# The last expert's slot for the dead residual rows in sixteen eight-row transfers instead of one, in a decode step with a 32-expert layer

## The chip, the cores and the metric

The kernel runs on one core of a Trainium2 chip. The metric is the device time of one execution in microseconds (us); before the change the median of three runs is 1077.85 us (1077.54 to 1078.44).

## The reference

One inference step of a decoder layer on 264 token rows (256 prompt rows and 8 sample rows, 1024 wide, float32): two token mixers, then a top-4-of-32 expert layer, then a gated per-layer embedding and a final norm. Nearly all of the weights belong to the experts:

```python
NE, D, FF = 32, 1024, 1024
def moe(x, w_r, b_r, w1, b1, w2, b2):
    xt = x.reshape(B * T, D)
    logits = xt @ w_r + b_r
    top_v, top_i = lax.top_k(logits, 4)
    gw = softmax(top_v)
    combine = sum(one_hot(top_i, 32) * gw[..., None], axis=1)
    out = zeros_like(xt)
    for e in range(32):
        hdn = xt @ w1[e] + b1[e]
        gate = minimum(hdn[:, :FF], 7.0)
        up = clip(hdn[:, FF:], -7.0, 7.0)
        act = (up + 1.0) * gate * sigmoid(1.702 * gate)
        out = out + combine[:, e:e + 1] * (act @ w2[e] + b2[e])
    return out
```

## The kernel before

The mixers come first, with their own weights (w_in, w_out). Then the experts are worked off one after another, in steps; a step takes up to 64 rows that chose its expert, gathers them, multiplies by w1 (8 MB) and w2 (4 MB), and scatters the result back. Should an expert have more than 64 rows, the steps go round the experts again; in the profiled run 32 steps are seen, one per expert.

The weights pass through a ring of five areas of 4 MB (tile `ring`). A step uses three quads: two for w1 and one for w2; quad j of step r lies in area (3r + j) mod 5. A quad has four slots of 1 MB, and in a slot each of the 128 partitions holds 8 KB. All transfers are issued by the SP engine (SyncE), in the order of its program: `refill` (L449) waits until TensorE has freed enough slots (`slots_free`, which TensorE raises at L1594 and L1629), and then issues the quad for five quads later, whole (4 MB, 128 rows of 32 KB) or in two halves (2 MB, 128 rows of 16 KB), by `load_quad` (L402, L416). The loops at L461 to L463 refill for the first period of five steps, the hardware loop at L464 for the periods behind it, and L468 to L470 for the last two steps. Then the four loads of w_pg for the tail follow.

The last expert's second w1 quad has its fourth slot elsewhere: the residual rows `h[:, 0:2, :]` (8 KB in each of 128 partitions) are dead once the rows have been cut into parts and the steps are counted. `load_ahead` (L396) fills that place with the slot's 1 MB, in one transfer of 128 rows of 8 KB from L351 that stands ahead of all refills of this part; TensorE waits for it at L1584, just before the last eight w1 matmuls of the last step, which read `ahead` in place of the ring.

TensorE's order in a step (L1536): 64 matmuls on w1 at L1590, the scatter of the step before (L1497, L1524), turning the activations, the gather for the next step (L1478), 32 matmuls on w2 at L1626.

```python
def load_ahead(e):
    src = a["w1"][0][bass.ds(e, 1)][:, FOUR * (W1_QUADS - 1) * P:FOUR * W1_QUADS * P, :].rearrange(
        "e (p q) n -> p (e q n)", q=FOUR)
    load(ahead, src[:, (FOUR - 1) * FF2:FOUR * FF2], ahead_in)
```

Of the kernel before, what the change touches and what calls it, by code (L numbers as in the profile page):

```python
# [1 line left out]

# [10 lines left out]
P = 128  # L13
# [9 lines left out]
def decode_step(nc, a, out):  # L23
# [4 lines left out]
    NE, FF2 = a["w1"].shape[1], a["w1"].shape[3]  # L28
# [23 lines left out]
    AREAS, FOUR, QUADS, W1_QUADS = 5, 4, SLOTS // 4, W1_SLOTS // 4  # L52
    PERIOD = AREAS
    LAST = NE % PERIOD
# [17 lines left out]
    EMBED_BLOCK = 3  # L72
    WARM_UP = 7
    IDLE_BANKS, EARLY_SLOT = ((4, 5), (7, 6)), 4
    TURN_AT = 2
    PARTS = 3

    with ExitStack() as ctx:
# [21 lines left out]
        def sem(name):  # L100
            return ctx.enter_context(nc.semaphore(name))
# [81 lines left out]
        ahead = h[:, 0:2, :].rearrange("p t d -> p (t d)")  # L183
# [18 lines left out]
        ahead_in = sem("ahead_in")  # L202
# [130 lines left out]
        def in_halves(g):  # L333

            return g % QUADS >= W1_QUADS or g in HALVES_AT_FIRST
# [13 lines left out]
        def _(sp):  # L349
            def load(dst, src, s, single_elements=False):  # L350
                sp.dma_start(dst, src, allow_slow_non_contiguous=single_elements).then_inc(s, 16)  # L351
# [18 lines left out]
            for dst, name in ((wab, "w_a"), (wxb, "w_x")):  # L370
                src = a[name][0].rearrange("(b q) i j -> q i b j", q=2)
# [21 lines left out]
                    load(b1_parts[NE * part:NE * (part + 1), q * HALF:(q + 1) * HALF],  # L393
                         b1_cut[NE * q:NE * (q + 1), part, :], b1_placed)

            def load_ahead(e):  # L396

                src = a["w1"][0][bass.ds(e, 1)][:, FOUR * (W1_QUADS - 1) * P:FOUR * W1_QUADS * P, :].rearrange(
                    "e (p q) n -> p (e q n)", q=FOUR)
                load(ahead, src[:, (FOUR - 1) * FF2:FOUR * FF2], ahead_in)  # L400

            def load_quad(r, j, e, part=None, without_ahead=False):  # L402

                s = (QUADS * r + j) % AREAS
                if j < W1_QUADS:
                    src = a["w1"][0][bass.ds(e, 1)][:, FOUR * j * P:FOUR * (j + 1) * P, :].rearrange(
                        "e (p q) n -> p (e q n)", q=FOUR)
                    dst = area[s]
                    if part is not None:
                        cols = slice(2 * part * FF2, (2 * part + (1 if without_ahead else 2)) * FF2)  # L410
                        dst, src = dst[:, cols], src[:, cols]
                else:
                    src = a["w2"][0][bass.ds(e, 1)][:, FOUR * part * P:FOUR * (part + 1) * P, :].rearrange(
                        "e (p q) n -> p (e q n)", q=FOUR)
                    dst = area[s][:, 2 * part * FF2:2 * (part + 1) * FF2]
                sp.dma_start(dst, src).then_inc(whole_in[s] if part is None else half_in[s][part], 16)  # L416
# [26 lines left out]
            load_quad(1, 1, 1, 1)  # L443
            sp.wait_ge(steps_ready, 1)
            blocks = sp.value_load(n_steps[0:1, 2:3], min_val=BLOCKS[0] - 1, max_val=BLOCKS[-1] - 1)
            load_ahead((blocks * PERIOD + (NE + PERIOD + LAST - 1)) % NE)

            def refill(earlier, more, r, j, parts, last=False):  # L449

                s, g = (QUADS * r + j) % AREAS, QUADS * (PERIOD * more + r) + j - AREAS
                e = (earlier * PERIOD + (PERIOD * more + r)) % NE
                if parts == 1:
                    sp.wait_ge(slots_free, earlier * (PERIOD * SLOTS) + (FOUR * g + FOUR))
                    load_quad(r, j, e)
                else:
                    for part in range(2):
                        sp.wait_ge(slots_free, earlier * (PERIOD * SLOTS) + (FOUR * g + 2 * part + 2))
                        load_quad(r, j, e, part, last and (j, part) == (W1_QUADS - 1, 1))

            for r in range(1, PERIOD):  # L461
                for j in range(2 if r == 1 else 0, QUADS):
                    refill(0, 0, r, j, 2 if in_halves(QUADS * r + j) else 1)  # L463
            with sp.Fori(0, blocks) as i:  # L464
                for r in range(PERIOD):
                    for j in range(QUADS):
                        refill(i, 1, r, j, 1 if j < W1_QUADS else 2)
# [751 lines left out]
        def _(pe):  # L1219
# [284 lines left out]
            def samples_in():  # L1504

                for b in range(KD):
                    c = SAMPLES_AT + b * NS
                    ins = pe.transpose(bank[2][:, c:c + NS], h[0:NS, 2, b * P:(b + 1) * P], ident[0:NS, 0:NS])
                ins.then_inc(turned, 1)

            def turn_first_wpick():

                pe.wait_ge(wpick_ready, 1)
                for t, rows in TILES:
                    ins = pe.transpose(bank[2][:, t * P:t * P + rows], wpick[0:rows, t, :], ident[0:rows, 0:rows])
                ins.then_inc(wpick_turned, 1)
# [19 lines left out]
            def step(period, phase, tail=False):  # L1536
# [34 lines left out]
                for k in range(W1_SLOTS):  # L1571
                    if started and k == EARLY_SLOT:
                        pe.wait_ge(steps_ready, 1)
                        samples_in()
                        turn_first_wpick()
                    in_pieces = in_halves(QUADS * i + k // FOUR) if type(i) is int else tail
                    if k % (2 if in_pieces else FOUR) == 0:
                        filled(k // FOUR, (k % FOUR) // 2)
                    if k % 2 == 0:
                        s = (QUADS * phase + k // FOUR) % AREAS  # L1580
                        pair = area[s][:, (k % FOUR) * FF2:(k % FOUR + 2) * FF2]
                    w = pair[:, (k % 2) * FF2:(k % 2 + 1) * FF2]
                    if tail and phase == LAST - 1 and k == W1_SLOTS - 1:
                        pe.wait_ge(ahead_in, 16)  # L1584
                        w = ahead
                    for part in range(2):
                        for m in range(2):
                            r = slice(CAP * m, CAP * (m + 1))
                            c = part * FF + m * HALF
                            ins = pe.matmul(bank[part][r, :], xgT[:, (k % FOUR) * W1_QUADS + k // FOUR, :], w[:, c:c + HALF],  # L1590
                                            start=False, stop=(k == W1_SLOTS - 1), skip_group_check=True)
                        if part == 0 and k == W1_SLOTS - 1:
                            ins.then_inc(gate_made, 1)
                    ins.then_inc(slots_free, 1)  # L1594
# [21 lines left out]
                for j in range(W2_SLOTS):  # L1616
                    if j == TURN_AT and not (tail and phase == LAST - 1):
                        turn_gathered(i + 1)
# [15 lines left out]
            blocks = pe.value_load(n_steps[0:1, 1:2], min_val=BLOCKS[0], max_val=BLOCKS[-1])  # L1634
# [167 lines left out]
```

## Time and profile before

| | |
|---|---|
| median of three runs | 1077.85 us (1077.54 to 1078.44) |
| the profiled execution, its own time | 1079.1 us |
| its span, first to last instruction | 1077.4 us |
| TensorE busy in the span | 1048.3 us (97%) |
| TensorE's granted clock | 0.997 of full speed |
| moved by the DMA engines | 427.26 MB, 397 GB/s over the span |

The span is the stretch that the traced instructions cover; the execution's time is 1.7 us longer. A window of the profile gives, in its two last columns, the mean busy share of the core's 16 DMA engines and the GB/s that they moved; a share over 1 means that packets overlap in the records. A wait is written in brackets behind the row that waited: how long the engine was idle before it, and what released it.

### The profile page before, as it was taken

The numbers are of one execution on the slowest core, as the hardware profiler recorded it, in microseconds if no ns is written. First come the engines' busy times: TensorE is split into PE (matmuls) and PEld (weight loads), VectorE is DVE, ScalarE is ACT, GpSimd is POOL, SyncE is SP. The second block draws the span as 40 slices with busy tenths as digits, with TensorE's granted clock in tenths as the row PEclk, the third lists the DMA queues.
The fourth block names the chain that finished last, engine by engine and source line by source line (L and its number), as shares of the span: only waits on it lengthen the run. The fifth ranks groups of instructions, "written<-read, shape, count | busy, mean of one in ns | idle before, by whom it ended". The sixth has DMA issues, their size and how long they took to land.

```text
span 1077.4 us, 14353 instructions
## 1 busy us (share of the span) xinstructions
PE 1048.3 (97%) x5848; PEld 492.2 (46%) x5848; DVE 271.9 (25%) x755; ACT 166.2 (15%) x298; POOL 18.1 (2%) x26
## 2 busy tenths in 40 slices
PE   8999999999999999999999999999999999999997
PEld 6873544444444444444454444443434334334466
DVE  6673611111111111111111111111111111111143
ACT  2631411111111110011111110111111011001134
POOL 0200200000000000000000000000000000000001
PEclk9999999999999999999999999999999999999999
DMA  9976799999999999999999999999999999999931
GB/s 305 381 284 265 297 426 429 426 434 430 431 428 428 424 430 431 431 430 433 431 428 429 428 430 426 431 428 431 431 431 428 435 426 434 428 423 427 423 130 40
DMA packets 28685, 427.26 MB, mean 397 GB/s; under 512 B 4480, under 2 KB 5504, under 8 KB 10200
## 3 DMA queue, kind: packets, MB, share of 16 engines
q1 hardware_dynamic: 28632, 426.45, 93.9%
q8 instruction: 46, 0.75, 0.3%
q14 instruction: 7, 0.06, 0.0%
HBM read 424.61 MB, written 1.43 MB: 395 GB/s over the span
## 4 chain that ended last, share of the span: by engine, by line
PE 79%; DMA 19%; SPq 1%; DVE 1%; ACT 0%; issue 0%; ACTq 0%
PE bank L1590 32%; PE bank L1626 18%; DMA ring<-in_w 18%; PE bank L1497 5%; PE bank L1259 4%; PE bank L1478 3%; PE bank L1704 3%; PE bank L1338 3%; PE bank L1524 2%; PE bank L1606 2%; PE bank L1489 2%; DMA w_in<-in_w_in 1%; PE bank L1613 1%; PE bank L1568 1%; PE bank L1424 1%; SPq L351 1%
## 5 line engine op out<-in xcount | busy, mean ns | idle before, releaser
L1590 PE MATMUL bank<-ring,xgT 128*64 128x512 f32 x2040 | 447.2, 594 | 15.1 <-DMA ring<-in_w 14.9
L1590 PEld LDWEIGHTS bank<-ring,xgT 128*64 128x64 f32 x2040 | 146.6, 137 | 296.9 <-issue 267.3
L1626 PE MATMUL bank<-ring,actT 128*64 128x512 f32 x1024 | 233.6, 598 | 0.4 <-ACT actT L692 0.4
L1140 DVE TENSOR_SCALAR wpick<-slot_no,pos,share 128x128 f32<-128x128 f32 (+1 forms) x96 | 27.1, 339 | 380.9 <-PE bank L1590 380.9
L1626 PEld LDWEIGHTS bank<-ring,actT 128*64 128x64 f32 x1024 | 68.0, 136 | 115.0 <-issue 110.6
L690 ACT ACTIVATE sig<-gmin 128x512 f32<-128x512 f32 x32 | 20.2, 630 | 441.2 <-DVE gmin L1146 441.2
L1078 DVE TENSOR_TENSOR xgT<-bank,vecT 128x512 f32<-128x512 f32 x32 | 22.1, 692 | 208.7 <-PE bank L1489 208.0
L1497 PE MATMUL bank<-wpickT,y 64*128 64x256 f32 x528 | 66.2, 389 | 0.5 <-ACT y L706 0.5
L1497 PEld LDWEIGHTS bank<-wpickT,y 64*128 64x128 f32 x528 | 48.2, 186 | 31.7 <-issue 26.0
L703 ACT ACTIVATE y<-bank 128x512 f32<-128x512 f32 x31 | 18.5, 597 | 227.3 <-PE bank L1626 227.3
L1146 DVE TENSOR_SCALAR gmin<-bank 128x512 f32<-128x512 f32 x32 | 22.1, 692 | 106.5 <-PE bank L1590 106.5
L1478 PE MATMUL bank<-x_parts,pick 128*64 128x512 bf16 x372 | 46.1, 383 | 0.0
L1259 PE MATMUL bank<-nT,w_in 128*128 128x264 f32 x192 | 44.0, 388 | 1.4 <-DMA w_in<-in_w_in 1.4
L1259 PEld LDWEIGHTS bank<-nT,w_in 128*128 128x128 f32 x192 | 36.2, 190 | 8.6 <-DMA w_in<-in_w_in 1.8
L1524 PEld LDWEIGHTS bank<-wpickT,y 64*128 64x128 f32 x528 | 34.9, 188 | 1.5
L692 ACT ACTIVATE actT<-bank 128x512 f32<-128x512 f32 x32 | 19.1, 597 | 92.4 <-PE bank L1606 92.4
L1524 PE MATMUL bank<-wpickT,y 64*128 64x8 f32 x528 | 31.6, 242 | 0.0
L1704 PE MATMUL bank<-tail_nT,w_pg 128*128 128x264 f32 x128 | 29.4, 387 | 0.0
L1489 PEld LDWEIGHTS bank<-ident,sig 128*128 128x128 f32 x124 | 17.3, 209 | 25.2 <-issue 25.2
L1704 PEld LDWEIGHTS bank<-tail_nT,w_pg 128*128 128x128 f32 x128 | 24.0, 190 | 4.2 <-DVE tail_nT L1169 0.3
L1478 PEld LDWEIGHTS bank<-x_parts,pick 128*64 128x64 bf16 x372 | 18.4, 109 | 16.5
L1606 PE MATMUL bank<-ident,gmin 128*128 128x128 f32 x128 | 23.9, 309 | 0.0
(287 smaller groups left out, 612.4 us busy)
## 6 DMA issues: line engine op xcount, KB each, us to landing
ring<-in_w SPq DMA_DIRECT2D x53, 4096.0 KB, 35.0
ring<-in_w SPq DMA_DIRECT2D x85, 2048.0 KB, 31.2
w_in<-in_w_in SPq DMA_DIRECT2D x3, 2048.0 KB, 14.8
w_out<-in_w_out SPq DMA_DIRECT2D x1, 4096.0 KB, 24.3
w_pg<-in_w_pg SPq DMA_DIRECT2D x4, 1024.0 KB, 23.7
w_in<-in_w_in SPq DMA_DIRECT2D x3, 512.0 KB, 8.0
h<-in_x_prompt SPq DMA_DIRECT2D x1, 1024.0 KB, 10.0
w_pp<-in_w_pp SPq DMA_DIRECT2D x1, 1024.0 KB, 8.1
```

The source lines that it names most:

```text
L1078: dve.tensor_tensor(xgT[:], bank[3][:].rearrange("p (k s) -> p k s", k=KD), g_ffn_wide, ALU.mult).then_inc(xgT_ready, 1)
L1140: ins = dve.tensor_scalar(wpick[0:rows, t, :], slot_no[0:rows, :], pos[0:rows, t, bass.ds(i, 1)], share[0:rows, t, bass.ds(i, 1)], ALU.is_ ...
L1259: ins = pe.matmul(bank[b % 4][:, 0:T], w_in[g][:, k, blk * P:(blk + 1) * P], nT[:, k, :], start=(k == 0), stop=(k == KD - 1))
L1338: ins = pe.matmul(bank[MIX_BANKS[t] + m][:], src[:, t * P:(t + 1) * P], w_out[:, k, halves(m)], start=first, stop=last)
L1478: pe.matmul(bank[3][CAP * m:CAP * (m + 1), :], pick[:, t, :], x_parts[:, q, t, halves(m)], start=(t == 0 and q == 0), stop=False, skip_gro ...
L1489: ins = pe.transpose(bank[3][:, q * P:(q + 1) * P], xg_rows[:, :, q], ident[:])
L1497: ins = pe.matmul(residual(b), y[r, c * P:(c + 1) * P], wpickT[r, 0:SEQ], start=False, stop=last, skip_group_check=True)
L1524: ins = pe.matmul(bank[2 * m][:, at_c:at_c + NS], y[r, c * P:(c + 1) * P], wpickT[r, SEQ:T], start=True, stop=True, skip_group_check=True)
L1590: ins = pe.matmul(bank[part][r, :], xgT[:, (k % FOUR) * W1_QUADS + k // FOUR, :], w[:, c:c + HALF], start=False, stop=(k == W1_SLOTS - 1), ...
L1606: ins = pe.transpose(bank[1][:, c * P:(c + 1) * P], act_rows[:, :, c], ident[:])
L1626: ins = pe.matmul(bank[2][CAP * m:CAP * (m + 1), :], actT[:, half:half + CAP], pair[:, c:c + HALF], start=(f == 0), stop=(f == FF // P - 1 ...
L1704: ins = pe.matmul(bank[GATE_BANKS[b]][:, 0:T], w_pg[:, k, b * P:(b + 1) * P], tail_nT[:, k, :], start=(j == 0), stop=(j == KD - 1), skip_g ...
```

## The change

`load_ahead` takes a slice of rows, and is called sixteen times with eight partitions each. The expert's number is computed once, where the one call stood. In the loop over the first period's refills, two pieces are issued behind each of the first eight refills. TensorE waits for all sixteen: the semaphore's 256 in place of 16.

```diff
+    AHEAD_ROWS = 8
...
-            def load_ahead(e):
+            def load_ahead(e, rows):
...
-                load(ahead, src[:, (FOUR - 1) * FF2:FOUR * FF2], ahead_in)
+                load(ahead[rows, :], src[rows, (FOUR - 1) * FF2:FOUR * FF2], ahead_in)
...
-            load_ahead((blocks * PERIOD + (NE + PERIOD + LAST - 1)) % NE)
+            last_expert = (blocks * PERIOD + (NE + PERIOD + LAST - 1)) % NE
...
+            pieces = iter(range(0, P, AHEAD_ROWS))
             for r in range(1, PERIOD):
                 for j in range(2 if r == 1 else 0, QUADS):
                     refill(0, 0, r, j, 2 if in_halves(QUADS * r + j) else 1)
+                    for p in itertools.islice(pieces, 2):
+                        load_ahead(last_expert, slice(p, p + AHEAD_ROWS))
...
                     if tail and phase == LAST - 1 and k == W1_SLOTS - 1:
-                        pe.wait_ge(ahead_in, 16)
+                        pe.wait_ge(ahead_in, P // AHEAD_ROWS * 16)
                         w = ahead
```

On SP, at the end of the loads that fill the ring for the first time, the order before is this (`h<-in_w` is the slot for the last expert, `ring<-in_w` a refill, ISA the setting of a register):

```order
L416 DMA ring<-in_w 128x4096 [waits xs_low_ready,xs_h,logits_made,b1_placed]
L445 TENSOR_LOAD n_steps [waits steps_ready]
L445 ISA x2
L351 ISA
L351 DMA h<-in_w 128x2048
L416 DMA ring<-in_w 128x4096 [waits slots_free] x8
L416 DMA ring<-in_w 128x8192 [waits slots_free]
```

With the change, the same place on SP (its lines stand two further down in the file):

```order
L418 DMA ring<-in_w 128x4096 [waits xs_low_ready,xs_h,logits_made,b1_placed]
L447 TENSOR_LOAD n_steps [waits steps_ready]
L447 ISA x2
L418 DMA ring<-in_w 128x4096 [waits slots_free] x2
L353 ISA
L353 DMA h<-in_w 8x2048
L353 ISA
L353 DMA h<-in_w 8x2048
L418 DMA ring<-in_w 128x4096 [waits slots_free] x2
```

The transfer of 128 rows is gone from ahead of the first refill; behind each of eight refills (the two halves of one, or a whole one) stand two transfers of eight rows. The other engines issue what they issued before.

## Rows read from the trace of the kernel before

**Rows 1.** The page: busy time of the engines, the DMA's slices and queues.
```profile
PE 1048.3 (97%) x5848; PEld 492.2 (46%) x5848; DVE 271.9 (25%) x755; ACT 166.2 (15%) x298; POOL 18.1 (2%) x26
...
DMA  9976799999999999999999999999999999999931
...
q1 hardware_dynamic: 28632, 426.45, 93.9%
q8 instruction: 46, 0.75, 0.3%
```
**Rows 2.** Waits of TensorE: line, waited for: us in all, times, longest.
```profile
PE bank L1590 <- DMA ring<-in_w: 14.9, 9, 2.2
```
**Rows 3.** TensorE in order of time, 640 to 1077: start, us, matmuls, [idle before].
```profile
695.50 7.09 PE L1590 MATMUL bank<-ring,xgT 128*64 128x512 f32 x32 [1.37 <-DMA ring<-in_w]
...
960.59 7.09 PE L1590 MATMUL bank<-ring,xgT 128*64 128x512 f32 x32 [1.43 <-DMA ring<-in_w]
...
1020.93 1.89 PE L1590 MATMUL bank<-h,xgT 128*64 128x512 f32 x8
...
1037.37 7.39 PE L1704 MATMUL bank<-tail_nT,w_pg 128*128 128x264 f32 x32
```
**Rows 4.** SP's issues in order of time, 128 to 131.
```profile
128.63 0.35 SPq L351 DMA_DIRECT2D h<-in_w  x1
130.13 0.34 SPq L416 DMA_DIRECT2D ring<-in_w  x1
```
**Rows 5.** Windows around the slot's transfer, and two of the stream behind it.
```profile
128.50:129.00 0.50, 0.50 (x4) 0.14 (x2) 0.46 (x4) 0.00 (x0) 0.00 (x0) 1.00 0.14 33
129.00:129.50 0.50, 0.50 (x6) 0.15 (x4) 0.45 (x4) 0.00 (x0) 0.00 (x0) 1.00 0.00 0
...
131.00:132.00 1.00, 1.00 (x6) 0.29 (x4) 0.18 (x1) 0.00 (x0) 0.00 (x0) 1.00 0.97 410
...
140.00:142.00 2.00, 2.00 (x12) 0.69 (x10) 1.00 (x2) 0.44 (x1) 0.00 (x0) 1.00 0.99 426
142.00:144.00 2.00, 2.00 (x29) 1.84 (x26) 1.77 (x3) 0.19 (x1) 0.00 (x0) 1.00 1.02 434
```
**Rows 6.** DMA issues, 110 to 330: KB each, median us from issue to landing.
```profile
ring<-in_w SPq DMA_DIRECT2D x11, 4096.0 KB, 18.7
h<-in_w SPq DMA_DIRECT2D x1, 1024.0 KB, 4.8
```
**Rows 7.** DMA issues, 130 to 131: the first refill.
```profile
ring<-in_w SPq DMA_DIRECT2D x1, 2048.0 KB, 9.3
```
**Rows 8.** Line L416 (the ring's transfers, halves and whole): time to landing.
```profile
DMA to landing us min/median/max: 7.2/32.9/42.3
```
**Rows 9.** DMA packets, 129.4 to 131.6, where the slot's transfer runs.
```profile
DMA packets 74, 0.60 MB, mean 272 GB/s; under 512 B 1, under 2 KB 1, under 8 KB 1
```
**Rows 10.** Windows at the end of the DMA stream.
```profile
1026.00:1028.00 2.00, 1.63 (x11) 0.82 (x12) 0.00 (x0) 0.94 (x2) 0.00 (x0) 1.00 1.03 414
1028.00:1029.00 1.00, 1.00 (x8) 0.33 (x6) 0.00 (x0) 0.00 (x0) 0.00 (x0) 1.00 0.77 307
1029.00:1032.00 3.00, 3.00 (x16) 1.04 (x14) 0.00 (x0) 0.00 (x0) 0.00 (x0) 1.00 0.51 203
1032.00:1035.00 3.00, 2.52 (x14) 0.88 (x12) 0.00 (x0) 0.66 (x2) 0.00 (x0) 1.00 0.51 209
1035.00:1036.00 1.00, 1.00 (x20) 0.93 (x16) 0.00 (x0) 0.29 (x1) 0.00 (x0) 1.00 0.30 123
1036.00:1037.00 1.00, 1.00 (x16) 0.96 (x16) 0.36 (x3) 0.55 (x2) 0.00 (x0) 1.00 0.03 12
```
**Rows 11.** Windows with the early loads of 32 and 64 rows.
```profile
21.00:22.00 1.00, 1.00 (x6) 0.85 (x5) 1.00 (x1) 1.00 (x1) 0.00 (x0) 1.00 1.17 195
22.00:23.00 1.00, 0.52 (x3) 0.10 (x1) 1.00 (x2) 0.47 (x2) 0.00 (x0) 1.00 1.18 185
23.00:24.00 1.00, 0.05 (x1) 0.06 (x1) 0.96 (x4) 0.00 (x0) 0.00 (x0) 1.00 0.98 189
```
**Rows 12.** Waits of SP, 128 to 260.
```profile
SPq L416 <- PE bank L1590: 63.3, 16, 6.5
SPq L416 <- PE bank L1626: 51.2, 6, 13.1
```

More of the change, by code:

```diff
@@ L1 @@
+import itertools
 from contextlib import ExitStack
```

## The prediction

> **What bounds the kernel now.** I read the page first, then TensorE's waits, then the DMA windows. TensorE is busy for 97% of the span, which looks like the bound, but the DMA engines stand at nine tenths or more from the sixth slice of 27 us nearly to the end [rows 1]. The waits decide between the two: TensorE waits nine times for a ring transfer, 14.9 us in all [rows 2], first before the matmuls at 695.50 and last before those at 960.59 [rows 3]. So until about 690 TensorE lives on what the ring holds ahead, and then the DMA stream sets the pace. The stream started near 130, when the first slots came free [rows 4, 5], and has run without a hole since. Hence a microsecond more in the stream, anywhere from 130 on, comes back at 960 and at the end, and the reader must count not instructions but DMA engine time.
>
> One more reading matters. The stream doesn't end on all sixteen engines at once. In the last windows the busy share falls from 1.03 to 0.51 at about 1028.5, stays there for six microseconds, and is 0.03 after 1036 [rows 10]. Half of the engines are done some 7.5 us (1028.5 to 1036) before the other half. A transfer lands when its slowest engine has landed, so **the late eight engines set the time**, and the early eight have 7.5 us to spare. The last load, w_pg, is used at 1037.37 [rows 3], right behind the late eight. A source of the lag is in sight: 46 instruction transfers of 16 KB beside the kernel's own queue [rows 1]; but no view says on which engine a packet ran.
>
> **The change, part by part.** The bytes are the same: 1 MB leaves one place and returns in 16 pieces of 64 KB. The times below are added to the profiled execution's own 1079.1 us, which lies 1.25 us above the median of the runs shown, 1077.85; I give the sum against that median.
>
> *The transfer that goes.* It was issued at 128.63, when the DMA engines had run dry (shares 0.14 and 0.00), and moved from about 129.5 on [rows 4, 5]. The first refill followed at 130.13 and took 9.3 us to land [rows 7], where the quickest ring transfer of the run took 7.2 [rows 8]. So every engine gets the refills 9.3 - 7.2 = 2.1 us earlier. It isn't the whole 1 MB / 430 GB/s = 2.4 us (the rate: 426 at a share of 0.99 [rows 5]), since part of the slot's transfer lay in a gap that now stays empty. Ends: 0.9 us (2.4 less the 1.5 us between the two issues) and 2.4; I take 2.1, because it is measured on the very refill.
>
> *The pieces that come.* In the window of the slot's transfer 73 packets of more than 8 KB or just that made 0.60 MB, 8.2 KB each [rows 9]: a row of 8 KB is one packet. A piece of eight rows is then eight packets, and eight engines at most carry it; the other eight carry nothing in its place. Before, each engine had 8 rows of the slot; now the eight that take part have 16 each if it is always the same eight, which I assume as each piece has the same shape. At the stream's rate an engine moves 430 / 16 = 26.9 GB/s, a row takes 0.305 us and sixteen take 4.9. That is the lower end.
>
> A row can cost more, since all eight go to eight neighbouring partitions. The trace has a stretch of narrow loads at 21 to 24: 32 rows of 2 KB, and 64 rows of 256 bytes. The engines are as busy there as ever (shares 0.98 to 1.18), but move 185 to 195 GB/s [rows 11]: about 172 GB/s per full share against 430, so a byte costs 2.5 times as much. With this factor a row costs 0.76 us and sixteen cost 12.2. The upper end takes the same rows per destination: 172 / 32 = 5.4 GB/s for a row, which eight rows at a time can't exceed, so a row takes 1.52 us and sixteen 24.3. I take 12.2, the factor of the nearest loads themselves: the pieces are narrower, but in packets of 8 KB where those were of 2 KB and less.
>
> The Trainium skill has a rule on this (SBUF — State Buffer, Door 1: The DMA port swizzle): four neighbouring partitions share one of 16 ports, and bandwidth goes by the ports reached. That case is a rival below.
>
> *Where the pieces lie.* If they are carried by the early eight, these come out 12.2 - 2.1 = 10.1 us later than now, against 7.5 us to spare: **they become the late ones, by 2.6 us**. The old late eight come out up to 2.1 us earlier, which then buys nothing.
>
> *The rest, at nothing.* SP issues 16 transfers at about 0.35 us where it issued one [rows 4], two in a row between refills, with a register setting before each. The cover is SP's own waiting: 114.5 us in 22 waits for slots from 128 to 260 [rows 12]; and a refill in this stretch takes 18.7 us to land [rows 6], mostly queueing, so an issue that is 0.8 us late finds the queue full. Without that cover it would cost 0.8 us for each of eight refills. The slot is wanted at 1020.93 [rows 3], over 800 us behind the last piece, so its later landing and TensorE's wait for 256 cost nothing. The refills of the first period may land 10 us later than now; TensorE waits for none until 695.50 [rows 3], so that isn't seen before. TensorE's own work is unchanged.
>
> *Sum:* +12.2 - 2.1 - 7.5 = +2.6 us, 1080.4 us against the median. Its own ends: a row at 1.9 times the full-rate price gives about 0, one at 3.2 times +6.
>
> **The rivals.**
>
> *The early eight stay early.* If a row costs less than 9.6 / 16 = 0.6 us (about twice the full-rate price), the early eight keep within their spare time, and the late eight decide, which now start 2.1 us earlier and carry none of the slot. That is the gain: -2.1 us at the best, 1075.8. For it speaks that the pieces are few, two at a time, and that the engines needn't arrive together. Against the full gain: pieces for the upper partitions go where late engines are writing too, and push them; their own 64 KB each come back to them in the worst case, 2.4 us, and the gain is gone (+0.3). Middle: -1, 1076.8. The point is a row's price of 0.6 us.
>
> *The pieces fall on the late eight.* Then nothing is to spare, and the whole 10.1 us arrive at the end: 1088 (from +2.8, at the lowest price). What speaks against it: the late engines must have been made late by something that the others don't get, and eight-row transfers were hardly there before. [...]
>
> *Full sharing.* Every row waits for three others: 4 x 0.305 = 1.22 us, 19.5 for sixteen, and +19.5 - 2.1 - 7.5 = +9.9 us, 1087.8. It needs the engines in step at each piece; [rows 11], with a factor of 2.5, stand between. By the Trainium skill (SBUF — State Buffer, Door 1: The DMA port swizzle) this is the case to expect.
>
> *Nothing happens.* Were the sixteen pieces dealt over all sixteen engines in turn, each would carry 8 rows as before, the sum would lie within the start's 2.1 us and the price of narrow rows, and the time stays within 1 us of 1077.85.
>
> **How the numbers follow.** A measurement of this kernel tells about 0.2% (2.2 us) from no change. The forecast (early eight carry the pieces and become late, 0 to +6) has 0.44, of which 0.28 lie over +2.2. The early eight staying early has 0.30: 0.09 beyond -2.2 or so close that the runs would show it, 0.21 within. Pieces on the late eight 0.08 and full sharing 0.08, both slower. Nothing 0.10. So slower has 0.28 + 0.08 + 0.08 = 0.44, the same 0.16 + 0.21 + 0.10 = 0.47, faster 0.09. Though the single class "same" is the largest, the likeliest mechanism ends at +2.6, and the predicted time is its: 1080.4 us. The range runs from the best of the first rival, short of its last tenth, 1075.9, to +6.6, 1084.5; it leaves out the two dear rivals (0.16) and a few hundredths below. The forecast's own range is 1077.8 to 1084.
>
> **What would show it.** Right: the gap at 128.5 to 131 is empty in the DMA windows and the first refill lands in about 7.2 us; the stretch from 131 to 190 moves fewer GB/s at the same share, since some engines crawl through pieces; the last windows show no clean step to 0.51 but a mixed end; TensorE's waits for the ring begin before 695 and sum to about 17.5 us in place of 14.9. Wrong: if the step to 0.51 at the end is still there, only shorter, and the waits sum to less than 14.9, the first rival holds. If the step is longer than 7.5 us and the waits sum to 25, the pieces are on the late eight. If the step and the waits are as now, nothing happened.

## The result, and the profile after

The changed kernel takes **1089.83 us**, the median of four runs (1089.18 to 1091.32), against 1077.69 us (1077.50 to 1078.44) for the kernel before on the same chip: 12.1 us more, a ratio of 1.0109 with a 95% interval of 1.0097 to 1.0120. That is slower by 1.1%, clear of the noise, and outside the range that was given, 1075.9 to 1084.5. The profiled execution took 1089.37 us, with a span of 1087.7 us.

The page of the changed kernel, the rows that answer to [rows 1], its GB/s by slice, and the costliest group:

```profile
PE 1051.5 (97%) x5848; PEld 492.6 (45%) x5848; DVE 271.9 (25%) x755; ACT 166.1 (15%) x298; POOL 17.3 (2%) x26
...
DMA  9975899999999999999999999999999999999921
GB/s 323 380 302 220 330 391 372 391 407 430 430 425 429 433 430 433 429 431 430 430 430 427 430 430 425 431 430 427 431 435 428 430 432 428 428 427 426 422 113 40
...
L1595 PE MATMUL bank<-ring,xgT 128*64 128x512 f32 x2040 | 450.4, 597 | 23.9 <-DMA ring<-in_w 23.5
```

The same two rows of the kernel before:

```profile
GB/s 305 381 284 265 297 426 429 426 434 430 431 428 428 424 430 431 431 430 433 431 428 429 428 430 426 431 428 431 431 431 428 435 426 434 428 423 427 423 130 40
...
L1590 PE MATMUL bank<-ring,xgT 128*64 128x512 f32 x2040 | 447.2, 594 | 15.1 <-DMA ring<-in_w 14.9
```

The DMA row (the busy share by slice) reads as before: nine tenths from the sixth slice on. The GB/s row under it does not: the slices from 136 to 245 us show 391, 372, 391 and 407 where the rest of the run has 430. The engines are as busy as ever and move less. The w1 matmuls take 450.4 us busy and 23.9 us of idle time before them; in the kernel before it was 447.2 and 15.1. Together that is 12.0 us more, which covers the 10.3 us by which the two spans differ.

The waits of TensorE that answer to [rows 2], and TensorE's first such wait in order of time, which answers to [rows 3]:

```profile
PE bank L1595 <- DMA ring<-in_w: 23.5, 16, 2.6
```

```profile
382.04 7.09 PE L1595 MATMUL bank<-ring,xgT 128*64 128x512 f32 x32 [1.29 <-DMA ring<-in_w]
```

Sixteen waits in place of nine, and the first at 382 us, not 695: what the ring holds ahead is used up earlier.

Windows of the changed kernel: the stretch in which the sixteen pieces run, all behind it, and then four microseconds at a time within that stretch (the two last columns are the DMA share and the GB/s):

```profile
132.00:236.00 104.00, 104.00 (x601) 44.74 (x603) 21.25 (x56) 12.34 (x23) 0.00 (x0) 1.00 1.01 387
...
300.00:1000.00 700.00, 675.84 (x3800) 285.01 (x3798) 127.48 (x336) 70.59 (x128) 0.00 (x0) 1.00 1.00 429
...
136.00:140.00 4.00, 4.00 (x24) 1.43 (x22) 1.13 (x2) 0.57 (x1) 0.00 (x0) 1.00 1.02 424
140.00:144.00 4.00, 4.00 (x46) 3.21 (x44) 1.93 (x5) 0.66 (x2) 0.00 (x0) 1.00 0.99 344
144.00:148.00 4.00, 4.00 (x23) 1.45 (x21) 0.00 (x0) 0.88 (x2) 0.00 (x0) 1.00 1.04 434
148.00:152.00 4.00, 4.00 (x22) 1.58 (x20) 1.41 (x5) 0.00 (x0) 0.00 (x0) 1.00 1.02 365
152.00:156.00 4.00, 4.00 (x24) 1.42 (x22) 0.00 (x0) 0.60 (x1) 0.00 (x0) 1.00 0.96 338
156.00:160.00 4.00, 4.00 (x20) 1.30 (x18) 0.00 (x0) 0.00 (x0) 0.00 (x0) 1.00 1.00 426
```

The same two stretches of the kernel before:

```profile
132.00:236.00 104.00, 104.00 (x605) 44.91 (x603) 21.86 (x59) 12.00 (x22) 0.00 (x0) 1.00 1.01 426
...
300.00:1000.00 700.00, 684.65 (x3884) 290.87 (x3880) 131.50 (x345) 71.87 (x130) 0.00 (x0) 1.00 1.00 429
```

This is the whole result in two numbers. Between 132 and 236 us the stream moves 387 GB/s instead of 426: (426 - 387) x 104 / 426 = 9.5 us of stream time are gone. Behind that both kernels move 429. The four-microsecond rows show where: around each pair of pieces the rate falls to 338 to 365, and between pairs it is 424 to 434. The share stays near 1 throughout, on the mean of all sixteen engines.

The end of the stream, for [rows 10]:

```profile
1036.00:1038.00 2.00, 1.63 (x11) 0.99 (x12) 0.25 (x2) 0.94 (x2) 0.00 (x0) 1.00 0.88 360
1038.00:1040.00 2.00, 2.00 (x12) 0.70 (x10) 0.00 (x0) 0.00 (x0) 0.00 (x0) 1.00 0.82 338
1040.00:1042.00 2.00, 2.00 (x12) 0.63 (x10) 0.00 (x0) 0.00 (x0) 0.00 (x0) 1.00 0.47 186
1042.00:1044.00 2.00, 2.00 (x12) 0.59 (x8) 0.00 (x0) 0.00 (x0) 0.00 (x0) 1.00 0.14 55
1044.00:1046.00 2.00, 1.52 (x16) 1.08 (x14) 0.00 (x0) 0.66 (x3) 0.00 (x0) 1.00 0.13 53
1046.00:1048.00 2.00, 2.00 (x24) 1.59 (x23) 1.07 (x5) 1.08 (x3) 0.00 (x0) 1.00 0.02 6
```

The clean half at 0.51 is gone; the four microseconds from 1042 to 1046 belong to a share of 0.14, some two engines of sixteen. All of it ends ten microseconds later than before.

### The profile page after: what moved, and what is told of

Same layout as the page of the kernel before. It is cut to its first block, busy times and chain, and to the rows that moved or that the text cites. A ratio compares the mean times of both kernels' runs of the same rounds, so it can differ in the third digit from the quotient of the medians.

```text
span 1087.7 us, 14398 instructions
## 1 busy us (share of the span) xinstructions
PE 1051.5 (97%) x5848; PEld 492.6 (45%) x5848; DVE 271.9 (25%) x755; ACT 166.1 (15%) x298; POOL 17.3 (2%) x26
## 4 chain that ended last, share of the span: by engine, by line
PE 65%; DMA 32%; SPq 1%; DVE 1%; ACT 0%; issue 0%; ACTq 0%
DMA ring<-in_w 31%; PE bank L1595 24%; PE bank L1631 15%; PE bank L1502 4%; PE bank L1264 4%; PE bank L1483 3%; PE bank L1709 3%; PE bank L1343 3%; PE bank L1529 2%; PE bank L1611 1%; PE bank L1494 1%; DMA w_in<-in_w_in 1%; PE bank L1618 1%; PE bank L1429 1%; SPq L353 1%; PE bank L1573 1%
## 5 line engine op out<-in xcount | busy, mean ns | idle before, releaser
L1595 PE MATMUL bank<-ring,xgT 128*64 128x512 f32 x2040 | 450.4, 597 | 23.9 <-DMA ring<-in_w 23.5
L1611 PE MATMUL bank<-ident,gmin 128*128 128x128 f32 x128 | 23.9, 310 | 0.0
## 6 DMA issues: line engine op xcount, KB each, us to landing
w_pg<-in_w_pg SPq DMA_DIRECT2D x4, 1024.0 KB, 23.5
```

Source lines behind the costliest of these rows:

```text
L1611: ins = pe.transpose(bank[1][:, c * P:(c + 1) * P], act_rows[:, :, c], ident[:])
```

## The experiments

Three theories stood against each other. **A**: the rows of a piece, written to neighbouring partitions, crowd each other, and while they do the whole stream slows down, whichever engines carry the piece. **B**: small transfers as such are dear, by their number or their size. **C**: the loss is that of an imbalance: eight engines carry all sixteen pieces, come out later than the other eight, and set the end.

The table has every run that follows, the difference of the two medians of the same chip, and the rate of its profiled execution between 132 and 236 us (for two kernels the pieces lie ahead of that stretch). The rate orders the kernels much as the times do.

| kernel | us | before, us | difference | ratio, 95% | GB/s, 132 to 236 |
|---|---|---|---|---|---|
| the change: 16 x 8 neighbours | 1089.83 | 1077.69 | +12.1 | 1.0097 to 1.0120 | 387 |
| whole slot, behind the first refill | 1078.52 | 1078.04 | +0.5 | 0.9992 to 1.0011 | 431 |
| 16 x 128 rows of 512 bytes | 1081.20 | 1078.04 | +3.2 | 1.0019 to 1.0039 | 420 |
| 8 x 16 neighbours | 1088.71 | 1078.04 | +10.7 | 1.0076 to 1.0110 | 384 |
| 16 x 8, four apart | 1086.67 | 1078.04 | +8.6 | 1.0052 to 1.0098 | 403 |
| 16 x 8, only written four apart | 1086.85 | 1078.79 | +8.1 | 1.0056 to 1.0089 | 401 |
| 16 x 8, only read four apart | 1090.28 | 1078.79 | +11.5 | 1.0087 to 1.0125 | 385 |
| 4 x 32 neighbours | 1086.82 | 1078.79 | +8.0 | 1.0052 to 1.0085 | 396 |
| 16 x 8 neighbours, old place | 1086.67 | 1078.79 | +7.9 | 1.0058 to 1.0092 | |
| partitions 0 to 63, neighbours | 1083.12 | 1078.44 | +4.7 | 1.0027 to 1.0055 | 413 |
| partitions 0 to 63, four apart | 1079.54 | 1078.44 | +1.1 | 0.9998 to 1.0017 | 424 |
| partitions 64 to 127, four apart | 1082.25 | 1078.44 | +3.8 | 1.0022 to 1.0043 | 412 |
| 2 x 64 neighbours | 1083.45 | 1078.44 | +5.0 | 1.0029 to 1.0063 | 413 |
| 16 x 8, four apart, old place | 1088.75 | 1078.13 | +10.6 | 1.0083 to 1.0116 | |
| 4 x 32, four apart | 1078.87 | 1078.13 | +0.7 | 0.9998 to 1.0017 | 426 |
| 8 x 16, eight apart | 1084.97 | 1077.82 | +7.2 | 1.0050 to 1.0084 | 401 |
| 2 x 64, two apart | 1078.58 | 1077.82 | +0.8 | 0.9996 to 1.0016 | 430 |

### The move alone: the whole slot behind the first refill

```diff
-    AHEAD_ROWS = 8
+    AHEAD_ROWS = P
...
-                    for p in itertools.islice(pieces, 2):
+                    for p in itertools.islice(pieces, 1):
```

> One transfer of 128 rows as before the change, but behind the first refill instead of ahead of it: the move without the cutting. Theories A, B and C: the stream starts 2.1 us earlier and carries 2.4 us more, +0.3 us, 1077.5 to 1078.5. Rival (the place is what costs: leaving the idle gap at 128.5 to 131 unused and pushing the refills): +2 to +5 us, 1080 to 1083.

Measured: +0.5 us, and 431 GB/s in the window row:

```profile
132.00:236.00 104.00, 104.00 (x605) 45.00 (x605) 21.26 (x56) 12.00 (x22) 0.00 (x0) 1.00 1.01 431
```

The later place costs nothing that can be measured. This run also gives an estimate for the start: the slot's own bytes, 1 MB / 430 GB/s = 2.4 us, now stand in the full stream, and the sum is +0.5; so leaving the gap at 128 empty gives back about 1.9 us (1.2 to 3.3 by the interval of this run). The changed kernel's loss before that gain is then about 12.1 + 1.9 = 14.0 us for 1 MB, 75 GB/s.

### The number and size of transfers: sixteen pieces of all 128 rows

```diff
-                load(ahead[rows, :], src[rows, (FOUR - 1) * FF2:FOUR * FF2], ahead_in)
+                load(ahead[:, cols], src[:, (FOUR - 1) * FF2 + cols.start:(FOUR - 1) * FF2 + cols.stop], ahead_in)
...
-            pieces = iter(range(0, P, AHEAD_ROWS))
+            pieces = iter(range(0, FF2, FF2 // P * AHEAD_ROWS))
...
-                        load_ahead(last_expert, slice(p, p + AHEAD_ROWS))
+                        load_ahead(last_expert, slice(p, p + FF2 // P * AHEAD_ROWS))
```

> Sixteen pieces of 64 KB in the same places, but each takes 512 bytes in all 128 partitions instead of 8 KB in eight: same number of transfers, same size, all engines, rows everywhere. Theory A: no jam and no imbalance; 512-byte packets are somewhat dearer than 8 KB ones, so +0.3 to +4 us, 1078 to 1082. Theory B: as the change, 1089 to 1091. Theory C: as the kernel before, 1077.5 to 1079.

Measured: +3.2 us. The same sixteen transfers of 64 KB at the same sixteen places, in packets of 512 bytes, cost a quarter of what the change cost. Theory B, which gave 1089 to 1091 us, is not the cause. This run leaves a smaller price of +3.2 us, in which the packets of 512 bytes and a dip near 150 us that is taken up below are not told apart.

### The imbalance: eight pieces of sixteen rows

```diff
-    AHEAD_ROWS = 8
+    AHEAD_ROWS = 16
...
-                    for p in itertools.islice(pieces, 2):
+                    for p in itertools.islice(pieces, 1):
```

> Eight transfers of sixteen neighbouring rows (128 KB), one behind each of the eight refills: same bytes behind each refill, twice the rows at a time. Theory A: twice the memory side is reached, so the jam lasts half as long for the same bytes; the common loss of the change, about 9.7 us, falls to about 5, and the eight engines' own extra is gone: +2 to +6 us, 1080 to 1084. Theory B: half the transfers, half the price, +6, 1083 to 1085. Theory C: sixteen engines can share it evenly, +0.3, 1077.5 to 1079.

Measured: +10.7 us, above all three expectations: twice the rows at a time takes off little (A had +2 to +6). The end of its stream, in windows:

```profile
1040.00:1044.00 4.00, 4.00 (x20) 1.34 (x18) 0.00 (x0) 0.00 (x0) 0.00 (x0) 1.00 0.52 206
1044.00:1046.00 2.00, 1.52 (x10) 0.59 (x8) 0.00 (x0) 0.66 (x2) 0.00 (x0) 1.00 0.52 213
```

The half share of [rows 10] is back, only ten microseconds later: both halves of the engines were delayed alike, and the loss is nearly that of the change. Theory C, which gave no loss here, falls: the spread between engines is not what costs, the stream as a whole is late.

### The partitions: rows four apart, on both sides and on one

```diff
-                        load_ahead(last_expert, slice(p, p + AHEAD_ROWS))
+                        first = p // 32 * 32 + p % 32 // AHEAD_ROWS
+                        load_ahead(last_expert, slice(first, first + 29, 4))
```

> The same sixteen transfers of eight rows in the same places, but the eight rows of one transfer lie four partitions apart instead of side by side. Theory A (eight neighbouring rows jam one narrow part of the memory side, and the jam slows all sixteen engines): the jam is gone, the eight engines that carry the pieces lose only their own 16 x 0.305 = 4.9 us less the 2.1 us of the earlier start, so +0 to +3 us on the kernel before, 1078 to 1081, and the windows from 140 to 225 move over 415 GB/s at a share near 1. Theory B (every small transfer has a fixed price in the queue, about 12 / 16 = 0.75 us): as the change, 1089 to 1091. Theory C (it is the imbalance alone, eight engines carrying what sixteen carried): as the change, 1087 to 1091.

Measured: +8.6 us, 3.5 less than the change, with times that scatter by 5 us (1083.92 to 1089.27), so that its interval touches the change's: A's cure, but only in part, and short of the +0 to +3 that A had. The two one-sided runs give `load_ahead` a second slice for the destination, `ahead[there, :]`; in the first only that slice is four apart, in the second only the source's. (The slot's rows then lie in other partitions than the last expert's matmuls assume.)

> The sixteen transfers read eight neighbouring rows from memory as the change does, but write them four partitions apart. Each row of the last slot then lies in another partition than its activations, so the last expert's sums are not the reference's; the work is the same. Theory A1 (the crowding is at the written partitions): as with both sides apart, about 8 us over the kernel before and not 12, 1083 to 1088, and the first, third and fourth pair of pieces cost the stream nothing. Theory A2 (the crowding is in the memory that is read): as the change, 1089 to 1091, with every pair costing about 1.2 us.

> The other half of that pair: read four rows apart, write eight neighbouring partitions as the change does; the last expert's sums are again not the reference's. Theory A1: as the change, 1088 to 1091, every pair costs about 1.2 us from the first on. Theory A2: as with both sides apart, 1083 to 1088.

Measured: +8.1 us where the written rows lie apart, +11.5 us where the read rows do. Spacing the read rows makes no difference that can be told (the change has +12.1); the written side is what the first run's gain came from. The windows of the run with the written rows apart show that the gain is not spread evenly:

```profile
140.00:144.00 4.00, 4.00 (x42) 3.27 (x42) 2.63 (x6) 0.82 (x2) 0.00 (x0) 1.00 1.03 438
...
164.00:168.00 4.00, 4.00 (x22) 1.20 (x20) 0.70 (x2) 0.14 (x1) 0.00 (x0) 1.00 1.03 438
...
184.00:188.00 4.00, 4.00 (x20) 1.31 (x18) 0.00 (x0) 0.00 (x0) 0.00 (x0) 1.00 0.96 315
...
196.00:200.00 4.00, 4.00 (x46) 3.21 (x44) 1.92 (x5) 0.65 (x2) 0.00 (x0) 1.00 0.97 324
```

The pairs at 140 and 164, which write partitions below 64, leave the stream at 438; those at 184 and 196, which write partitions from 64 on, take it down to 315 and 324, as far as the changed kernel's pairs (338 to 344). The second pair, around 150, is an exception (369 and 346 GB/s from 148 to 156), taken up below.

### The two halves of the partitions

Each of three kernels loads half of the slot, in eight pieces behind the first four refills: `pieces = iter(range(0, P // 2, AHEAD_ROWS))` for the lower half, `range(P // 2, P, AHEAD_ROWS)` for the upper, and TensorE waits for half the count. The first has neighbouring rows, the two others rows four apart as above.

> Only partitions 0 to 63 of the slot are loaded, in eight pieces of eight neighbouring rows behind the first four refills (the other half of the slot is left out, so the last expert's sums are not the reference's). Theory A (each piece of eight neighbouring partitions holds up the whole stream, whatever engines carry it): the changed kernel lost 12.1 us over sixteen pieces and the absent transfer gains 1.4 to 2.1; so eight pieces cost 6 to 7 us, less the start: +4 to +5.5 us, 1082 to 1083.5. Rival (only the engines that carry pieces pay, and half the engines have 7.5 us to spare): the lower half's carriers are delayed by eight rows of 0.71 us, 5.7 less 2.1, within the spare: -1.5 to +1 us. In the windows, A: the share stays at 1 and the rate falls to 340 to 390 GB/s around each pair; rival: rate near 400.

> As the run on partitions 0 to 63, but the eight rows of a piece lie four partitions apart (again the upper half of the slot is left out). Theory A: the rows don't crowd, the pairs in the lower half cost the stream nothing, and what is left is the start's gain and the one unexplained stall of 1 to 2.4 us around 150: -1.5 to +2.5 us, 1076.5 to 1080.5. Rival (any small transfer of eight rows holds up the stream, wherever it writes): +4 to +5.5 us like the neighbouring rows. In the windows, A: 425 to 430 GB/s beside the pairs; rival: 340 to 390.

> Only partitions 64 to 127 of the slot, eight pieces with rows four partitions apart, behind the first four refills (the lower half is left out). In the run with all rows apart the last four pairs, which write the upper half, held the stream up by about 1 us each and three of the first four did not. Theory A1 (it is the upper half that is dear, wherever in time it stands): about 4 us for the four pairs less 1.4 to 2.1: +2 to +4 us, 1080 to 1082. Rival A2 (it was the later place, behind refills five to eight, that was dear, not the partitions): -1.5 to +1 us, as the lower half apart.

Measured: +4.7, +1.1 and +3.8 us. Partitions 0 to 63, four apart:

```profile
140.00:144.00 4.00, 4.00 (x42) 3.32 (x42) 2.57 (x6) 0.87 (x2) 0.00 (x0) 1.00 0.98 418
...
148.00:152.00 4.00, 4.00 (x22) 1.61 (x20) 1.41 (x5) 0.00 (x0) 0.00 (x0) 1.00 0.91 356
...
164.00:168.00 4.00, 4.00 (x22) 1.20 (x19) 0.75 (x2) 0.19 (x1) 0.00 (x0) 1.00 1.01 430
...
176.00:180.00 4.00, 4.00 (x22) 1.62 (x20) 1.41 (x5) 0.00 (x0) 0.00 (x0) 1.00 1.00 434
```

Partitions 64 to 127, four apart, behind the same refills:

```profile
140.00:144.00 4.00, 4.00 (x41) 2.99 (x38) 2.95 (x6) 0.63 (x1) 0.00 (x0) 1.00 1.04 352
...
152.00:156.00 4.00, 4.00 (x24) 1.46 (x22) 0.57 (x3) 0.60 (x1) 0.00 (x0) 1.00 1.01 344
...
164.00:168.00 4.00, 4.00 (x22) 1.31 (x18) 0.68 (x3) 0.00 (x0) 0.00 (x0) 1.00 0.95 324
...
176.00:180.00 4.00, 4.00 (x20) 1.47 (x18) 1.41 (x5) 0.00 (x0) 0.00 (x0) 1.00 0.96 344
```

Everything but the rows read and the partitions written to is the same in these two kernels. Eight rows apart in the lower half cost next to nothing: so the transfer's size (B) is not enough for a loss. Eight neighbours in the same half cost 3.6 us more, and eight rows apart in the upper half 2.7 us more, with a dip to 324 to 352 GB/s at each of the four pairs; the load of the engines that carry them is uneven in all three, so an uneven load (C) cannot make the difference. Whether it is the other rows read or the other partitions written that sets the two halves apart was not tested by itself; the spacing of the read rows made no difference above. One thing stays unexplained: the dip of the lower half at 148 (356 GB/s), which the runs with 512-byte pieces and with all rows apart show too (354 and 369 GB/s), and the run that moves the whole slot doesn't (430).

### The size of a transfer: 32 and 64 neighbours

As the run with sixteen rows, with `AHEAD_ROWS = 32` (four transfers) and `AHEAD_ROWS = 64` (two).

> Four transfers of 32 neighbouring rows (256 KB), one behind each of the first four refills. Theory A with the price set by how many rows share the narrowest part: sixteen rows at a time cost 12.3 us of stream for the 1 MB in the trace, 32 reach twice as many partitions per transfer, so about half, 5 to 7 us, of which 1.4 come back from the earlier start: +3.5 to +6 us, 1081.5 to 1084. Theory B (a price per transfer): a quarter of the pieces of the change, +3, 1080 to 1082. Theory C (imbalance alone; 32 rows go evenly over sixteen engines): +0.5, 1078 to 1079.

> The whole slot in two transfers of 64 rows, one behind each of the first two refills. 8, 16 and 32 neighbouring rows per transfer cost +12.1, +10.0 and +7.3 us against the kernel before, 128 rows +0.2. If the loss goes by the share of the partitions that a transfer reaches at a time: 64 rows lie between 32 and 128, +2 to +5 us, 1080 to 1083. If every transfer narrower than 128 rows moves at the same 90 to 100 GB/s: 1 MB takes 11 us, less 2.4 as it would have taken anyway: +8 us. If only transfers of 32 rows and fewer suffer: -1 to +1.

Measured: +8.0 us, more than was expected, and +5.0 us. (The second text quotes +10.0, +7.3 and +0.2 us for 16, 32 and 128 rows by the ratios; by the medians they are those of the table.) With the start's estimated 1.9 us added, 1 MB costs 14.0 us in pieces of 8 neighbours, 12.6 of 16, 9.9 of 32, 6.9 of 64 and 2.4 of 128. Up to 64 rows, a doubling takes off a tenth to a third; only from 64 to 128 does the price fall to less than half.

### The size, with the rows spread over all partitions

```diff
-                        load_ahead(last_expert, slice(p, p + AHEAD_ROWS))
+                        load_ahead(last_expert, slice(p // AHEAD_ROWS, P, 4))
```

with 32 rows in a transfer, and the same with 16 rows eight apart and 64 rows two apart.

> Four transfers of 32 rows, one behind each of the first four refills, as in the run with 32 neighbouring rows (+7.3 us), but each transfer's rows lie four partitions apart over all 128. If what counts is how many of the partitions' groups a transfer reaches (A): no crawl, the slot costs what its bytes cost, -1 to +2.5 us, 1077 to 1080.5. If the loss goes by the number of rows in a transfer: +7 to +8 us like the neighbours. If only rows in the upper half collide (as in the runs of eight rows apart): half of the loss, +2.5 to +5 us.

> Eight transfers of 16 rows, one behind each of the first eight refills, each with its rows eight partitions apart over all 128. 16 neighbours cost +10.0 us; 32 rows spread over all partitions cost +0.7 against +7.3 for neighbours. If spreading over the whole memory is enough at any size: the start's gain of 1.9 us and the slot's own bytes, 1 MB at 430 GB/s = 2.4 us: about +0.5, range -0.5 to +2 us. If a transfer must also fall in with the partitions that its engines write for the refills (as the upper half of eight rows apart was dear and the lower was not): part of the loss stays, +3 to +7 us. If narrow transfers are slow by their row count: +10.

> Two transfers of 64 rows, every second partition, behind the first two refills. 64 neighbours cost +5.0 us. If spreading is what counts: +0.5, range -0.5 to +2 us. If rows two apart still crowd (each pair of rows in a group of four neighbours), some of the loss stays: +2 to +4. If it goes by the row count: +5.

Measured: +0.7, +7.2 and +0.8 us. The rows of 32 apart and of 16 apart, for the stretch of the pieces:

```profile
132.00:236.00 104.00, 104.00 (x605) 44.87 (x603) 21.57 (x58) 12.00 (x22) 0.00 (x0) 1.00 1.01 426
```

```profile
132.00:236.00 104.00, 104.00 (x605) 44.88 (x606) 21.28 (x56) 12.01 (x22) 0.00 (x0) 1.00 1.01 401
```

With 32 and with 64 rows the spread takes the whole loss away: +0.7 is about the slot's own 2.4 us less the start's 1.9. At 32 and 64 rows the number of rows in a transfer isn't the cause then, and the partitions written are. With 16 rows the spread is not enough; it takes off a third (10.7 to 7.2), and whether the rest goes by the 16 rows or by the partitions that they leave out is open.

### The pieces alone, at the old place

All sixteen pieces stand where the one call stood, ahead of the first refill, with neighbouring rows and with rows four apart.

> The sixteen eight-row transfers in the place of the one, ahead of the first refill, where the DMA engines have run dry. Theory A: the pieces still crowd, one behind another, on the eight engines that carry them, and the first refills are slowed beside them; what they cost is no smaller than 4.9 us on those eight engines and up to 16 x 1.22 = 19.5: +4 to +14 us, 1082 to 1092. Rival (what costs is that the pieces meet the stream of refills): +0 to +3 us, 1078 to 1081.

> All sixteen pieces at the old place, ahead of the first refill, where nothing else is in flight, but with the eight rows of each piece four partitions apart. With neighbouring rows at this place the pieces ran at 92 GB/s (0.713 us for a row) and the time was +8.6 us against the kernel before. If the rows of a piece crowd each other by themselves (A): apart they run at full rate, 0.305 to 0.31 us for a row, sixteen rows in 4.9 us instead of 11.4, also for the upper half, since no refill is there to collide with: 6.5 us less than with neighbours, +1 to +3 us, 1079.5 to 1081.5. If the upper half is slow by itself: those eight pieces stay at 0.6 to 0.7 us a row, +4 to +6 us. If an eight-row transfer moves at 92 GB/s wherever it writes: +8 to +9 as before.

Measured: +7.9 and +10.6 us. The second contradicts what was expected of it (+1 to +3). (The +8.6 us that its text quotes for the first compares times of two chips; on one chip it is +7.9.) Windows while the pieces run, first neighbours, then apart:

```profile
130.00:140.00 10.00, 10.00 (x55) 3.68 (x51) 1.73 (x8) 1.79 (x3) 0.00 (x0) 1.00 0.71 116
```

```profile
130.00:140.00 10.00, 10.00 (x55) 3.68 (x51) 1.77 (x8) 1.79 (x3) 0.00 (x0) 1.00 0.27 79
```

and SP's issues, in the same order:

```profile
127.70 8.12 SPq L353 DMA_DIRECT2D h<-in_w  x16
```

```profile
127.56 13.76 SPq L353 DMA_DIRECT2D h<-in_w  x16
141.36 2.19 SPq L418 DMA_DIRECT2D ring<-in_w  x4
```

Apart, the engines are busy for 0.27 and move 79 GB/s, 293 GB/s for a full share; as neighbours 116 / 0.71 = 163. So the rows do run faster apart, but SP now issues one piece in 13.76 / 16 = 0.86 us in place of 0.51, and with nothing else in the queue that sets the pace: 65.5 KB in 0.86 us are 76 GB/s. The first refill is issued at 141.36, 11.2 us later than before [rows 4], about as much as the +10.6. In the stream the longer issues are covered by SP's waiting: the run with the lower half apart has them too, at +1.1.

## Why the prediction was wrong, point by point

*What bounds the kernel: right.* The loss in the stream between 132 and 236 us comes back at the end: 9.5 us by the windows, 10.3 in the span, and TensorE's waits begin at 382.

*The start, -2.1 us: right* within what can be told: about 1.9, by the estimate from the run that moved the whole slot. The first refill lands 7.7 us after its issue in place of 9.3 [rows 7]:

```profile
ring<-in_w SPq DMA_DIRECT2D x1, 2048.0 KB, 7.7
```

*The price of a row, 0.76 us: nearly right where pieces run alone, too high in the stream.* At the old place the window of 132 to 137 us has 97 GB/s; a piece of 65.5 KB then takes 0.68 us. The factor of the narrow loads [rows 11] came near, in part by luck: of the 890 packets between 21 and 23.5 us there, 751 are under 512 bytes. In the stream the packet records of the changed kernel's trace, which no view prints one by one, give the pieces' 128 packets 0.49 us each on average, and 0.31 in the run with the whole slot. Sixteen of them are 7.8 us, within the 9.6 at which the prediction's own first rival sets in: by its rule the kernel should have become faster.

*Who pays: wrong. This is the step that failed:* "eight engines at most carry it; the other eight carry nothing in its place". The price was charged to eight engines and to the pieces' own rows; the other eight engines, and the refills in flight beside the pieces, were charged nothing. Had that been so, 12.2 us on half of the engines would have taken 6.1 us off the mean of the stretch and the slot's own bytes have given 2.4 back, which leaves (104 - 3.7) / 104 x 431 = 416 GB/s. The window has 387 at a full share. By the rate alone that could still be eight engines at nearly twice the price. The end rules it out: eight engines left alone would be done by 1036 at the latest, as before [rows 10], and the share would stand near one half from there on, but it is 0.88 and then 0.82 up to 1040. The packet records say who lost. Of the packets that start between 132 and 236 us, the pieces' own took 23 us of engine time more than at full rate (26.8 GB/s for an engine, 16 KB in 0.61 us), and those of the refills (16 KB and more) 143 us more, against 7 in the run with the whole slot. Over sixteen engines that is 1.4 and 8.9 us: most of the loss is in the refills that run beside the pieces, whichever engines carried those. The run with sixteen rows, which had nearly the same loss and the clean half share at its end, says the same; and that carrying pieces alone costs little is shown by the lower half apart.

*The spare 7.5 us: real, but of no use.* They can hide a delay of the early engines only, and both halves came out late. The term -7.5 falls out of the sum, and what remains is 12.2 - 2.1 = +10.1. That this is near the measured +12.1 is luck: the 12.2 was the time of eight engines for their own rows, and what was measured is mostly the refills' loss. (The 14.0 above is the +12.1 with the start added back, and no second measurement.)

*The rivals.* "Pieces on the late eight" gave 1088, the nearest number, by the wrong road: the end shows no longer step at 0.51, but a mixed end with about two engines last. "Full sharing" gave +9.9 us; it had the right place (neighbouring partitions), but at 1.22 us a row, where 0.49 was measured, spent on eight engines and with the 7.5 taken off. The chance for both together was 0.16, too little.

*The rest, at nothing: right as far as it was tested.* Behind the first four refills, four transfers spread over all partitions and eight with their rows apart in the lower half leave the time within 1.1 us of what it was; for all sixteen there is only the +3.2 of the run with 512-byte rows, which holds more than the issues. TensorE's wait for 256 costs nothing, as the last eight w1 matmuls of the last step, which read the slot, start without one:

```profile
1031.22 1.89 PE L1595 MATMUL bank<-h,xgT 128*64 128x512 f32 x8
```

Of the signs to look for, the fewer GB/s at the same share, the mixed end and the earlier waits all came; the waits sum to 23.5 us, not 17.5. The gap at 128.5 to 131 was not seen empty, since the first refill, issued at 127.99, filled it.

**What is shown and what is not.** Shown: the loss lies in the stretch of the pieces, mostly in the refills beside them, and depends on which partitions a transfer writes, at equal sizes, counts and places. Not shown: why. By the Trainium skill (SBUF — State Buffer, Door 1: The DMA port swizzle) 8, 16, 32, 64 and 128 neighbours reach 2, 4, 8, 8 and 16 ports, 16 rows eight apart 8, and 32 rows four apart and 64 two apart all 16. The runs agree in order: of those that move the whole slot in packets of 8 KB behind the first refill, the three that reach all 16 are the ones without a loss. The page gives 32 and 64 neighbours the same bandwidth. The packet records agree for the pieces themselves, with a median of 0.61 and 0.62 us, twice the 0.31 of the whole slot; but the times are +8.0 and +5.0 us, since the refills beside them lost 97 us of engine time with 32 and 33 with 64. Eight rows four apart reach 8 ports in either half, so that rule alone doesn't tell +1.1 from +3.8. The Trainium skill (DMA: Bandwidth & Descriptors, The descriptor swizzle, and Why a DMA increments its semaphore by 16 and not by 1) gives the lower half of a full transfer to engines 0 to 7, and a transfer of eight rows to the lowest eight; rows in the upper half would then meet other engines at their ports. That fits the +1.1 and +3.8, but no view shows which engine carried a packet, so it stays a reading, and whether it fits the transfers of 16, 32 and 64 spread rows can't be told.

No version tried beats the kernel before: the best that load the whole slot, in one transfer behind the first refill or in spread transfers of 32 or 64 rows, are within 0.1% of it.

## What to carry to other kernels

In a full DMA stream, judge a small transfer by the partitions that it writes, not by its bytes: 1 MB cost 2.4 us of stream time in one transfer to all 128 partitions, about as little in four of 32 rows spread over all of them, and some 14 in pieces of eight neighbours. Charge such a price to the whole stream: the loads in flight beside the transfer lost more than the transfer itself, and the spare time of some engines hid none of it. And look for it in the GB/s beside the share: a share of 1.0 with 387 GB/s where the neighbours have 430 is a stream that crawls.

## What the runs showed that was not expected

The whole stream slows down for transfers of eight rows (387 GB/s at a share of 1.01), and its big loads lose more time than the small ones. Eight rows four apart cost almost nothing in partitions 0 to 63 and nearly as much from 64 on as neighbours in the lower half (+1.1, +3.8 and +4.7 us). Spreading 16 rows over all partitions recovers a third of the loss, spreading 32 all of it. And SP issues a piece in 0.86 us at the old place when its rows lie four apart, against 0.51 when they are neighbours.
